# Front of a two-layer S5/GLA trunk on eight cores: norms ahead of the table pieces, hT split over ScalarE and VectorE, table stores and small products in another order

**Profiler page.** One profiled execution on the slowest core, in us unless ns is written; L12 is line 12 of the kernel. 1 busy time (PEld: TensorE's weight loads), 2 busy tenths in 40 slices (PEclk: granted clock), 3 DMA queues, 4 the chain that ended last, 5 costly groups with the idle time before them and its releaser, 6 DMA issues.

```text
span 1443.2 us, 21284 instructions; the slowest of 8 cores (1427.8 to 1443.2 us)
## 1 busy us (share of the span) xinstructions
PE 1143.6 (79%) x7648; PEld 631.8 (44%) x7648; DVE 937.7 (65%) x1402; ACT 668.6 (46%) x1150; POOL 120.1 (8%) x175
## 2 busy tenths in 40 slices
PE   0335899858878676899979698997986678999995
PEld 0214754334544453444434375444443455444442
DVE  5878689935445578889557755993554566345456
ACT  2357663635446553233226546373656564122242
POOL 2800000000210002000000000000000000000000
PEclk9766899969978555999989899998998655999998
DMA  9995639652971022366974956933120310469114
GB/s 177 197 134 146 143 83 149 100 111 23 132 95 27 23 57 37 67 93 94 213 126 133 185 171 135 86 74 81 26 30 15 56 45 10 65 122 199 15 59 175
DMA packets 181398, 141.09 MB, mean 98 GB/s; under 512 B 53744, under 2 KB 154672, under 8 KB 180272
## 3 DMA queue, kind: packets, MB, share of 16 engines
q1 hardware_dynamic: 94736, 98.74, 28.3%
q0 software_dynamic: 86560, 41.00, 25.1%
HBM read 136.96 MB, written 43.75 MB: 125 GB/s over the span
## 4 chain that ended last, share of the span: by engine, by line
PE 49%; DVE 27%; ACT 11%; issue 7%; DMA 5%; DVEq 0%; SPq 0%; ACTq 0%; POOL 0%; POOLq 0%
PE ps L1925 9%; PE ps L1998 7%; PE ps L1927 6%; PE ps L1505 4%; PE ps L1498 3%; DVE T L1284 3%; DVE T L1286 3%; PE ps L1194 3%; PE ps L1440 2%; DMA mb<-w_mod 2%; PE ps L1142 2%; DVE T L1285 2%; ACT hT L857 2%; PE ps L838 1%; DVE E L1292 1%
## 5 line engine op out<-in xcount | busy, mean ns | idle before, releaser
L1925 PE MATMUL ps<-hT,wbf 128*128 128x512 bf16 x768 | 182.3, 380 | 8.3 <-DVE tAb L1968 5.1
L1947 ACT ACTIVATE sg<-ps 128x512 f32<-128x512 f32 x96 | 57.4, 598 | 180.6 <-PE ps L1927 177.7
L1998 PE MATMUL ps<-mg,wbf 128*128 128x512 bf16 x512 | 115.5, 388 | 7.8 <-DVE mg L1969 7.8
L1925 PEld LDWEIGHTS ps<-hT,wbf 128*128 128x128 bf16 x768 | 73.6, 98 | 98.5 <-issue 14.9
L1362 PE MATMUL ps<-hT,wbf 128*128 128x512 bf16 x512 | 111.9, 379 | 0.0
L534 POOL DMA_DIRECT2D wbf<-w_in x42 | 37.0, 884 | 792.4 <-PE ps L1927 257.5
L1968 DVE TENSOR_TENSOR tAb<-sg,ps 128x512 f32<-128x512 f32 x64 | 43.9, 686 | 61.8 <-ACT sg L1947 60.9
L1998 PEld LDWEIGHTS ps<-mg,wbf 128*128 128x128 bf16 x512 | 50.9, 100 | 71.4 <-issue 13.6
L1194 PE MATMUL ps<-wbf,hT 128*128 128x256 bf16 x512 | 64.2, 288 | 18.0 <-ACT hT L2053 9.8
L1498 PE MATMUL ps<-hT,wbf 128*128 128x512 bf16 x256 | 78.1, 460 | 0.0
L1611 DVE TENSOR_TENSOR_SCAN CS<-maskc,LSP 128x512 f32<-128x512 bf16 x32 | 37.5, 1212 | 60.8 <-ACT LSP L1577 60.8
(11 more groups left out here) (271 smaller groups left out, 2234.7 us busy)
## 6 DMA issues: line engine op xcount, KB each, us to landing
wbf<-w_in POOLq DMA_DIRECT2D x32, 512.0 KB, 10.2
xt<-x SPq DMA_DIRECT2D x4, 2048.0 KB, 39.7
tb_bt<-stg SPq DMA_DIRECT2D x32, 256.0 KB, 3.2
Bt<-tb_bt SPq DMA_DIRECT2D x8, 1024.0 KB, 10.5
GT<-tb_gt SPq DMA_DIRECT2D x16, 512.0 KB, 7.2
mb<-w_mod POOLq DMA_DIRECT2D x16, 512.0 KB, 13.2
xo<-x SPq DMA_DIRECT2D x4, 2048.0 KB, 21.0
xs_scr<-xo SPq DMA_DIRECT2D x4, 2048.0 KB, 11.8
```

The lines of the kernel that those rows point to most:

```text
L1925: pe.i.matmul(b1[:], wm[:, kt, oc2 * 128:(oc2 + 1) * 128], hTs(kt, tt * 512, 512), start=(kt == 0), stop=(kt == 7))
L1947: s_ma.inc(act.i.activation(SG[q % 2][:], PS[(q % 2) * 2][:], AF.Sigmoid), l, part, b, oc2, tt)
L1998: mm = pe.i.matmul(PS[q % 6][:], wv[oc // 2][:, kt, (oc % 2) * 128:(oc % 2 + 1) * 128], mg[:, kt * T + tt * 512: kt * T + (tt + 1) * 512], ...
```

**Timings so far.**

| what | us or share |
|---|---|
| median of three runs | 1443.79 (1439.62 to 1446.38) |
| profiled execution | 1444.26, span of its slowest core 1443.2 |
| spans of the eight cores | 1427.8 to 1443.2 |
| PE busy | 1143.6 (79%) |
| DVE busy | 937.7 (65%) |
| ACT busy | 668.6 (46%) |
| DMA, mean | 98 GB/s |
| first matmul of the u stage (layer 0) | 127.60 |
| first matmul of the x stage (layer 0) | 171.85 |
| first step of the scan chain (layer 0) | 208.08 |

**Reference program.**

```python
def trunk_layer(x, cond, p, s5_re0, s5_im0, gla0):      # DEPTH = 2, D_MODEL = 1024
    mod = jax.nn.silu(cond) @ p['w_mod'] + p['b_mod']
    shift, scale, gate = jnp.split(mod[:, None, :], 3, axis=-1)
    h = rmsnorm(x, p['norm_g']) * (1.0 + scale) + shift
    proj = h @ p['w_in']
    u_a, gate_a, q, k, v, gate_b, g_low, m_a, m_b = jnp.split(proj, _split_points(), axis=-1)
    y_a, s5_re, s5_im = s5_branch(u_a, p, s5_re0, s5_im0)
    y_a = y_a * jax.nn.silu(gate_a)
    y_b, gla_s = gla_branch(q, k, v, g_low, p, gla0)
    y_b = y_b * jax.nn.silu(gate_b)
    merged = jax.nn.sigmoid(m_a) * (y_a @ p['w_pa']) + jax.nn.sigmoid(m_b) * (y_b @ p['w_pb'])
    x = x + gate * (merged @ p['w_o'])
    return x, s5_re, s5_im, gla_s

def s5_direction(u, lam_re, lam_im, log_dt, b_c, h0):
    lam = lax.complex(lam_re, lam_im)
    dt = jnp.exp(log_dt)[:, None]
    a_bar = jnp.exp(lam * dt)
    b_bar = ((a_bar - 1.0) / lam)[..., None] * b_c
    bu = jnp.einsum('gpc,blgc->blgp', b_bar, u)
    bu = bu.at[:, 0].add(a_bar[None] * h0)
    _, h = lax.associative_scan(_lin_combine, (broadcast(a_bar), bu), axis=1)
    return h
```

**Modification.** The order of FRONT is another: x of tile 3 comes right behind x of tile 2, the squares of tile 3 before the table pieces 3 to 7, and the pieces D 3 to D 7 all stand behind the last part of hT. VectorE makes hT of tiles 1 and 2 (new "H" items) and half of tile 3; ScalarE makes tile 0 and the other half of tile 3. B 3 and B 4 move from the front into the u stage, so B 3 to B 7 stand there behind steps 2, 4, 6, 8 and 10, and the Z items behind them move to later places. Two BtT pieces instead of four use PSUM banks 0 and 1 for their transposes. SyncE issues the GT store of piece b before the K store of piece b-1, the first of them before the last Bt load.

```diff
-    NBF = 4
+    NBF = 2
+    s_hTd = stream("hT_dve")
-    IN_U = [{0: [("B", 5, 0), ("B", 5, 1)], 5: [("B", 6, 0), ("B", 6, 1)], 8: [("B", 7, 0), ("B", 7, 1)], 11: [("Z", 0, 0)], 12: [("Z", 0, 1)], 14: [("Z", 1, 0)], 15: [("Z", 1, 1)]},
+    IN_U = [{2: [("B", 3, 0), ("B", 3, 1)], 4: [("B", 4, 0), ("B", 4, 1)], 6: [("B", 5, 0), ("B", 5, 1)], 8: [("B", 6, 0), ("B", 6, 1)], 10: [("B", 7, 0), ("B", 7, 1)], 12: [("Z", 0, 0)], 13: [("Z", 0, 1)], 15: [("Z", 1, 0)]},
...
-    IN_X = [{0: [("Z", 2, 0)], 1: [("Z", 2, 1)], 6: [("Z", 3, 0)], 7: [("Z", 3, 1)], 12: [("Z", 4, 0)], 13: [("Z", 4, 1)]},
+    IN_X = [{0: [("Z", 1, 1)], 1: [("Z", 2, 0)], 3: [("Z", 2, 1)], 5: [("Z", 3, 0)], 7: [("Z", 3, 1)], 10: [("Z", 4, 0)], 11: [("Z", 4, 1)], 14: [("Z", 5, 0)], 15: [("Z", 5, 1)]},
...
-    IN_G = [{1: [("Z", 5, 0)], 2: [("Z", 5, 1)], 5: [("Z", 6, 0)], 6: [("Z", 6, 1)], 9: [("Z", 7, 0)], 10: [("Z", 7, 1)]}, {}]
+    IN_G = [{0: [("Z", 6, 0)], 1: [("Z", 6, 1)], 4: [("Z", 7, 0)], 5: [("Z", 7, 1)]}, {}]
...
+    def sp_gt_out(l, b):     # the first half of the former sp_z: GT store of piece b
+    def sp_k_out(l, b):      # the second half: K store of piece b
...
         if l == 0:
-            sp.wait_ge(s_hT, 0, 2)
+            sp.wait_ge(s_hTd, 2)
...
+    def dve_norm_out(tt, xt):
+        for c in range(4 if tt == NTT - 1 else 0, 8):
+            dve.wait_ge(s_nx, 0, tt, c // 4)
+            ins = dve.on(dve.i.tensor_scalar(hTs(c, tt * 512, 512), xt[:, c * 512:(c + 1) * 512], gs[:, c:c + 1], modv[:, c:c + 1], ALU.mult, ALU.add), s_mod, 0, "gs")
+        s_hTd.inc(ins, tt)
+
     def act_norm_out(l, tt, xt):
         act.wait_ge(s_mod, l, "gs")
-        for c in range(8):
+        for c in range(4 if tt == NTT - 1 else 8):
...
-    FRONT = [("m", 0), ("m", 1), ("x", 0), ("D", 0), ("n", 0), ("B", 0), ("m", 2), ("x", 1), ("D", 1), ("n", 1), ("B", 1), ("m", 3), ("x", 2), ("D", 2), ("n", 2), ("B", 2),
-             ("m", 4), ("m", 5), ("m", 6), ("m", 7), ("x", 3), ("mod", 0), ("D", 3), ("sq", 3), ("h", 0), ("rt", 3), ("B", 3), ("h", 1), ("h", 2), ("B", 4), ("h", 3), ("D", 4), ("D", 5), ("D", 6), ("D", 7)]
+    FRONT = [("m", 0), ("m", 1), ("x", 0), ("D", 0), ("n", 0), ("B", 0), ("m", 2), ("x", 1), ("D", 1), ("n", 1), ("m", 3), ("x", 2), ("x", 3), ("D", 2), ("n", 2), ("B", 1),
+             ("m", 4), ("m", 5), ("m", 6), ("m", 7), ("sq", 3), ("mod", 0), ("h", 0), ("H", 1), ("H", 2), ("rt", 3), ("h", 3), ("H", 3), ("B", 2), ("D", 3), ("D", 4), ("D", 5), ("D", 6), ("D", 7)]
...
         wv = [pe_w("u", l, wb) for wb in range(2)]     # pe_u; it and s5_space also wait for s_hTd, NTT - 1
...
-        for b in range(1, 4):
+        for b in range(1, 3):
             for i in range(2):
                 sp_b(0, b, i)
         sp_aa(0)
-        for b in range(4, 8):
+        for b in range(3, 8):
             for i in range(2):
                 sp_b(0, b, i)
-            if b == 4:
-                sp_bt_in(0, 0)
-                sp_bt_in(0, 1)
-            if b >= 5 and b % 2 == 1:
-                sp_bt_in(0, b // 2)
+            if b in (3, 5, 6):
+                sp_bt_in(0, {3: 0, 5: 1, 6: 2}[b])
+        sp_gt_out(0, 0)
+        sp_bt_in(0, 3)
...
             for b in range(NG[l], 8):
-                sp_z(l, b)
+                if (l, b) != (0, 0):
+                    sp_gt_out(l, b)
+                if b > NG[l]:
+                    sp_k_out(l, b - 1)
+            sp_k_out(l, 7)
```

More of the change, by code:

```diff
@@ L643, in sp_z @@
     def sp_z(l, b):
+        sp_gt_out(l, b)
+        sp_k_out(l, b)
+    def sp_gt_out(l, b):
         jq, d = b // 2, b % 2
-        gtc, kb = g_tiles(l, b)
+        gtc = g_tiles(l, b)[0]
         sp.wait_ge(s_tv, l, "GTc", b)
         s_tgo[d].inc(sp.i.dma_start(out=TB_GT[l][d].ap()[:, jq * 2048:(jq + 1) * 2048], in_=gtc[:]), l, b)
+    def sp_k_out(l, b):
+        jq, d = b // 2, b % 2
+        kb = g_tiles(l, b)[1]
         sp.wait_ge(s_ta, l, "K", b, 1)
@@ L1186, in pe_u @@
             pe.wait_ge(s_nrt, 0, NTT - 1)
+            pe.wait_ge(s_hTd, NTT - 1)
         wv = [pe_w("u", l, wb) for wb in range(2)]
@@ L1219, in s5_space @@
             eng.wait_ge(s_hT, 0, NTT - 1)
+            eng.wait_ge(s_hTd, NTT - 1)
     def act_u(l):
@@ L2223, in prog_dve @@
                 dve_norm(0, n, XT[n], rstd0, XT[n])
+            elif what == "H":
+                dve_norm_out(n, XT[n])
             elif what == "D":
```

**Predicted.** ScalarE's makings of hT bound the kernel up to u, then TensorE and VectorE until the scan chain. Chain start at about 194 instead of 207 us, 13 us passing to the end: 1430.5 us, range 1424 to 1440.

**Effect.** New time over old: 0.9959, so close to no change.

The kernel after ran in 1442.12 us (median of 20 runs), the kernel before beside it in 1447.14. The ratio of the undisturbed runs is 0.9959, with a 95% interval of 0.9940 to 0.9977: faster by 0.4%, some 6 us, where 13 were forecast. (Some executions on eight cores are disturbed, one die running at a lower clock; the ratio leaves them out, and therefore differs a little from the ratio of the medians.)

A forecast was written before the change was run, and what follows sets the result against it.

The forecast's parts named there:

- Bound of the front: Up to the u stage: ScalarE's 32 makings of hT bind; moving 20 ends hT at about 108.5 us, 19 us earlier.
- VectorE enters the chain at 194 us: Entry to the scan chain, layer 0: about 194 us instead of 207, a gain of 13 us.
- the waits: VectorE before the scan chain: most of the 9.0 us store wait goes, 2 us of waits are left.
- What holds x: The u stage before x: TensorE's u steps are paced by VectorE's table pieces; two steps and transposes take about 4.4 us.
- VectorE's sum: VectorE from hT's end to the scan chain: 5 x 6.3 + 1.2 + 8 x 6.3 = 83 us, entry not before about 192.
- The gates have 14 us of slack: Gate projections on TensorE beside the scan chain: some 14 us of slack, so the 13 us gain passes to the end.
- The forecast's way to the other side: Late pieces delay TensorE's small products and VectorE; later stages give back the rest at lower clock; about 1446 us.

**Why the prediction was wrong: the front gained what was forecast, the stages behind it kept most of it back.**

**Bound of the front: right.** ScalarE's makings of hT were on the path until u began at 127.8 us; with 20 of 32 on VectorE, and norm 3 ahead of the table pieces, u began at 108.0 us, 19.8 us earlier; the prediction had 19. VectorE made the 20 in 9.3 us (16 in 7.39, 4 in 1.92), forecast 9.

**VectorE enters the chain at 194 us: wrong, it was 200.2.** The work was counted rightly, 5 x 6.3 + 1.2 + 8 x 6.3 = 83 us from 107 us on. The term that was mis-sized is the waits: 2 us forecast, 9.9 measured on the slowest core, 8.55 of them in one wait, that of GTc piece 3 for the product of piece 1. The change moves that product behind x step 0, thus behind 7.3 us of ScalarE's Ut copies; the diff shows it. The prediction looked at the wait for the store alone, which did vanish, though VectorE waited for such products in the kernel before too: 4.46, 1.69 and 2.05 us ahead of pieces 4, 5 and 7. The longest of them on the slowest core:

```profile
178.30 1.23 DVE L1011 TENSOR_TENSOR g<-Ask,Cck 128x1024 f32<-128x1024 f32 x1 [4.46 <-PE ps L1142]
```

But the place of that one product isn't the cause: put back into u alone, it let piece 3 begin at 159.7 us, and piece 4 then waited 9.1 us for the next product; the chain began at 200.3 us and y at 293.1, both unchanged. The products are tied to the steps of x, and VectorE, which makes a piece only when the product of the piece two before it is done, can't run ahead of them.

**What holds x: seen, but not in the sum.** The prediction said that the pieces would pace u. It took that for a delay in parallel to VectorE's sum; it is in series with it. With five BtT pieces behind hT, TensorE waited 5.8 us for BtT pieces and 3.5 us for the first GTc piece, and ran the next product and u step at half the clock, 2.6 us more. From the start of u to the start of x it needed 56.9 us instead of 45.0. Then come the first products of x, and only then VectorE's last five pieces, 32 us. With two of five instructions left out of BtT pieces 3 to 7, 12.3 us of VectorE's work, x, the chain and y all began 5.1 to 5.2 us earlier. That shows the pieces in front of x on the path. What became of the other half is read from that run's trace and not tested: ScalarE's copies waited for the stores of the staging buffers, 3.22 us in the longest wait, and TensorE for ScalarE.

**The gates have 14 us of slack: wrong, it was 3.6 us.** On the slowest core of the kernel before, the gates' last matmul ended at 282 us and the chain's last step began at 297 us, which looks like such a slack. But ScalarE's state copies stand behind fixed gate steps, and the second pass of the chain waits for them. Where VectorE did wait for a copy, in the kernel after and in four variants of it, y began 102.2 to 102.4 us after the first gate matmul; in the kernel before it was 105.8, so the slack was 3.6 us. Some 0.7 us of this came with the change itself, which leaves two small products fewer between the gates' matmuls (88.5 us from the first to the last of them instead of 89.2). The rows of the first state copy in the kernel before are of the same size: ScalarE waited 2.14 us for VectorE ahead of the copy, and the copy ended 1.53 us before VectorE's step that needs it.

The gates began only 2.7 us earlier, and 2.7 plus 3.6 is the 6.3 us gained at y. They begin when x is done, and x ran 26.0 us until the gates instead of 20.8: it holds nine small products instead of six, and the first product of piece 5, almost at its end, waited 1.30 us for VectorE, which had made pieces 3 to 5 one behind the other since its wait of 8.55 us ended. So the late start of piece 3 holds back the gates as well as the chain. With four steps left out of the first pass, VectorE reached the second pass 10.5 us earlier, waited 10.59 us for the first state copy, and y began at 293.4 us instead of 293.1. Thus with the gates where they were, even a chain begun at 194 us would not have brought y ahead of 293 us. In the kernel after, y follows the chain's entry by 92.9 us; with the copies behind earlier gate steps, and no wait for one, it was 92.0. Both paths bind within 0.9 us.

**Main cause of the measured outcome.** The kernel gained some 6 us because the split of hT, with norm 3 ahead of the table pieces, let u begin 19.8 us earlier, and no more because TensorE, in order, then waited inside u and x for table pieces that the change had put behind hT. The gain needs both parts of the change. Measured at y: the split alone gained 3.3 us (ratio 0.9986, interval 0.9959 to 1.0012), the rest of the change with all of hT on ScalarE gained nothing (299.7 us against 299.4, ratio 1.0003, interval 0.9987 to 1.0019), both together 6.3 us. Within the rest, the new order, the places of the small products and the order of the stores were not tested one by one. Of the 19.8 us won at u, 11.9 were lost between the start of u and that of x, where VectorE makes all five BtT pieces and the first GTc piece that TensorE waits for: 5.8 us and 3.5 us of waits and 2.6 us at half the clock. The remaining 7.9 us reached the chain as 7.0 and y as 6.3, and the kernel ended 0.41% (0.23 to 0.60%) earlier, some 6 us.

**Clock.** The forecast's way to the other side was that later stages give the gain back at a lower granted clock. It isn't needed for the outcome over all runs, 6.3 us at y and about 6 us at the end. In the one profiled execution of each kernel there is more movement: the lead was 9.8 us at the first matmul of u in layer 1 (818.98 and 809.22 us, medians over cores) and 3.7 us at the end (1435.9 and 1432.2), and from layer 1's y on the median granted clock was 0.863 before and 0.855 after. One execution each can't tell this from the spread between executions, so whether a small part was given back that way stays open.

The Trainium skill, page "VectorE: DVE Perf Modes", section "The perf-mode tier table", has fp32 tensor_scalar from SBUF in a mode twice as fast per element as fp32 tensor_tensor. The trace agrees in direction: 542 ns for a tensor_scalar of 512 columns in the making of hT (fp32 in, bf16 out), 690 ns for a tensor_tensor of 512 in the scan chain, fixed costs included in both.

**What to carry to other kernels.**

Slack between two engines is not the distance of their ends: look for the copies and waits that tie a step of one to a step of the other, and read how long the go-between was idle ahead of the first of them and how long before its need the copy was done (2.1 and 1.5 us here, where the ends lay 15 us apart). When work is put behind an early result, add it up along the chain "piece, product, next piece" and not per engine, since an in-order engine that waits in one stage begins the next late, and everything tied to that stage's steps moves with it. A wait that a trace names may only be the first of a row: taking away the named one helps only if the next doesn't end at the same moment, as here, where a wait of 8.55 us for one product became one of 9.1 us for the next.

**What the runs showed of the hardware.**

A wait of 3.5 us on TensorE cost more than itself. Granted clock and busy times of the kernel after on the slowest core, by stretches (us, then busy us and instructions of PE, PEld, DVE, ACT and POOL, the granted clock, DMA share, GB/s):

```profile
135.00:143.30 8.30, 6.46 (x66) 6.01 (x64) 7.34 (x8) 4.01 (x9) 0.00 (x0) 1.00 0.86 226
143.30:146.60 3.30, 0.00 (x0) 0.00 (x0) 3.13 (x4) 0.54 (x1) 0.00 (x0) 0.83 0.32 74
146.60:149.60 3.00, 2.88 (x14) 1.86 (x15) 2.97 (x3) 1.00 (x2) 0.00 (x0) 0.50 0.86 218
149.60:152.00 2.40, 2.40 (x13) 1.55 (x12) 2.33 (x3) 0.00 (x0) 0.00 (x0) 0.50 0.99 297
152.00:158.00 6.00, 6.00 (x57) 5.16 (x57) 5.38 (x5) 3.02 (x6) 0.40 (x1) 0.98 0.66 199
```

After the idle stretch the clock stood at 0.50 (1.2 of 2.4 GHz) from 146.6 to 152.0 us: the product took 1.75 us instead of 0.98 and the u step 3.63 instead of 1.83 (two steps in 3.66), 2.6 us more on the path. The waits of 1.75 us for BtT pieces left the clock at 1.00 (the first stretch, 135.0 to 143.3 us, holds one of them). The Trainium skill, page "TensorE: Matmul & The Clock Gate", section "What's actually happening", describes a clock gate at half rate when the engine has been idle; the trace agrees in the two levels.
